# Suffix sums of a stick-breaking attention: 32-bit products, or two rounded passes over high part and rest

### Which function is being tuned?

```python
def stick_breaking(q, k, v, q_pos, k_pos):
    z = jnp.einsum('bqhd,bkhd->bhqk', q, k, preferred_element_type=jnp.float32) * (SB_HEAD_DIM ** -0.5)
    mask = k_pos[None, :] < q_pos[:, None]
    log_beta = jax.nn.log_sigmoid(z)
    log_keep = jnp.where(mask, jax.nn.log_sigmoid(-z), 0.0)
    log_after = lax.cumsum(log_keep, axis=3, reverse=True) - log_keep
    w = jnp.where(mask, jnp.exp(log_beta + log_after), 0.0)
    o = jnp.einsum('bhqk,bkhd->bqhd', w, v.astype(jnp.float32))
    return o.astype(q.dtype)
```

### What was edited?

The block's softplus is split: ScalarE writes its high part, rounded to the narrower 32-bit form that TensorE takes in one pass (`att_high`), and VectorE writes what is left (`att_rest`, over the buffer of the logarithm). This is a new step, `att_split`, one item after the scores. TensorE multiplies both parts with rounded copies of the two matrices, so each 32-bit product becomes two rounded ones; only the first unit of the sample stays as it was. GpSimd adds the previous block's running sum into the new block as soon as that is split (so the sum moves along in `att_b`), and after TensorE's sums it writes the sum's high part and rest (`sum_high`, `sum_rest`) with a copy and a subtraction.

```diff
             job(MIX0 + _s, "att_after", _u)
+    for _u in range(NATT):
+        if att_at(_u) + 1 == _s:
+            job(MIX0 + _s, "att_split", _u)
...
-        att_s = at(take(1024), 2, 512)
+        att_s_off = take(1024)
+        att_s = at(att_s_off, 2, 512)
+
+        def two_heads(name, off):
+            return region(name, off, 1024).rearrange("p (e n) -> p e n", e=2)
+
+        att_rest = [two_heads(f"att_rest{j}", x) for j, x in enumerate(att_a_off)]
+        sum_high = two_heads("sum_high", att_s_off)
+        q3_off = q2_off + PAIRS * T
+        att_high = two_heads("att_high", q3_off)
+        sum_rest = two_heads("sum_rest", q3_off + 1024)
+        neg_l_r = region("neg_l_r", q3_off + 2048, P)
+        neg_ones_r = region("neg_ones_r", q3_off + 2048 + P, P)
...
             def att_after(u):
                 kind, hp, kb = ATT[u]
                 z = zz[u % 2]
-                pe.wait_ge(S["sp_r"], u + 1)
+                pe.wait_ge(S["sp_r"], 2 * u + 2)
                 first = kb == (KB - 1 if kind == "p" else KB)
-                if not first or kind == "d":
-
-                    pe.wait_ge(S["s_sum"], u)
-                b = att_b[u % 2]
-                sums = att_s
+                if not first:
+
+                    pe.wait_ge(S["s_sum"], 2 * u)
+                rest = att_rest[u % 2]
                 if kind == "p":
                     n = SEQ - kb * P
                     for e in range(2):
                         if not first:
-                            pe.matmul(z[:, e, P:n], neg_ones, sums[:, e, 0:n - P],
-                                      start=False, stop=False, skip_group_check=True)
-                        m = pe.matmul(z[:, e, 0:n], neg_l, b[:, e, 0:n],
-                                      start=False, stop=True, skip_group_check=True)
+                            for sums in (sum_high, sum_rest):
+                                pe.matmul(z[:, e, P:n], neg_ones_r, sums[:, e, 0:n - P],
+                                          start=False, stop=False, skip_group_check=True)
+                        for b in (att_high, rest):
+                            m = pe.matmul(z[:, e, 0:n], neg_l_r, b[:, e, 0:n],
+                                          start=False, stop=b is rest, skip_group_check=True)
+                elif first:
+                    w, b = PAIRS * DEC, att_b[u % 2]
+                    for e in range(2):
+                        m = pe.matmul(z[0:DEC, e, 0:w], neg_l[0:DEC, 0:DEC], b[0:DEC, e, 0:w], start=False, stop=True,
+                                      skip_group_check=True)
                 else:
-                    n = P if kb < KB else DEC
                     w = PAIRS * DEC
                     for e in range(2):
-                        if not first:
-                            pe.matmul(z[:, e, 0:w], neg_ones, sums[:, e, 0:w], start=False, stop=False,
+                        for sums in (sum_high, sum_rest):
+                            pe.matmul(z[:, e, 0:w], neg_ones_r, sums[:, e, 0:w], start=False, stop=False,
                                       skip_group_check=True)
-                        m = pe.matmul(z[0:n, e, 0:w], neg_l[0:n, 0:n], b[0:n, e, 0:w], start=False, stop=True,
-                                      skip_group_check=True)
+                        for b in (att_high, rest):
+                            m = pe.matmul(z[:, e, 0:w], neg_l_r, b[:, e, 0:w], start=False, stop=b is rest,
+                                          skip_group_check=True)
                 m.then_inc(S["zw_r"], 1)
...
+                act.wait_ge(S["consts"], 7)
+                act.activation(neg_l_r, neg_l, ACT.Copy)
+                act.activation(neg_ones_r, neg_ones, ACT.Copy)
...
+            def att_split(u):
+                act.wait_ge(S["sp_r"], 2 * u + 1)
+                if u > 0:
+                    act.wait_ge(S["zw_r"], u)
+                act.activation(att_view(att_high, u), att_view(att_b[u % 2], u), ACT.Copy).then_inc(S["l_r"], 1)
...
-                    dve.wait_ge(S["s_sum"], u - 1)
+                    dve.wait_ge(S["s_sum"], 2 * u - 1)
...
             def att_soft(u):
                 b, ln = att_view(att_b[u % 2], u), att_view(att_a[u % 2], u)
-                dve.wait_ge(S["l_r"], u + 1)
+                dve.wait_ge(S["l_r"], 2 * u + 1)
                 dve.tensor_tensor(b, b, ln, ALU.add).then_inc(S["sp_r"], 1)
+
+            def att_split(u):
+                dve.wait_ge(S["l_r"], 2 * u + 2)
+                dve.tensor_tensor(att_view(att_rest[u % 2], u), att_view(att_b[u % 2], u), att_view(att_high, u),
+                                  ALU.subtract).then_inc(S["sp_r"], 1)
...
-                s, b = att_s, att_b[u % 2]
+                b, before = att_b[u % 2], att_b[1 - u % 2]
+                n, w = (SEQ - kb * P, 0) if kind == "p" else (PAIRS * DEC, PAIRS * DEC)
+                pool.wait_ge(S["sp_r"], 2 * u + 2)
+                if u > 0:
+                    pool.wait_ge(S["s_sum"], 2 * u)
+                if kind == "d" and kb == KB:
+                    pool.memset(b[DEC:P, :, 0:n], 0.0).then_inc(S["s_sum"], 1)
+                elif kb > 0 and (kind == "d" or kb < KB - 1):
+
+                    lo = 0 if kind == "d" else P
+                    pool.tensor_tensor(b[:, :, lo:n], b[:, :, lo:n], before[:, :, 0:n - lo], ALU.add
+                                       ).then_inc(S["s_sum"], 1)
+                else:
+                    pool.sem_inc(S["s_sum"], 1)
                 pool.wait_ge(S["zw_r"], u + 1)
-                if u > 0:
-                    pool.wait_ge(S["s_sum"], u)
-                if kind == "p":
-                    n = SEQ - kb * P
-                    if kb == KB - 1:
-                        pool.tensor_copy(s[:, :, 0:n], b[:, :, 0:n]).then_inc(S["s_sum"], 1)
-                    elif kb > 0:
-
-                        pool.tensor_tensor(b[:, :, P:n], b[:, :, P:n], s[:, :, 0:n - P], ALU.add
-                                           ).then_inc(S["pool_c"], 1)
-                        cnt[0] += 1
-                        pool.wait_ge(S["pool_c"], cnt[0])
-                        pool.tensor_copy(s[:, :, 0:n], b[:, :, 0:n]).then_inc(S["s_sum"], 1)
-                    else:
-                        pool.memset(s[:, :, 0:PAIRS * DEC], 0.0).then_inc(S["s_sum"], 1)
+                if kb > 0:
+                    pool.wait_ge(S["s_sum"], 2 * u + 1)
+                    pool.tensor_copy(sum_high[:, :, 0:n], b[:, :, 0:n]).then_inc(S["pool_c"], 1)
+                    cnt[0] += 1
+                    pool.wait_ge(S["pool_c"], cnt[0])
+                    pool.tensor_tensor(sum_rest[:, :, 0:n], b[:, :, 0:n], sum_high[:, :, 0:n], ALU.subtract
+                                       ).then_inc(S["s_sum"], 1)
                 else:
-                    n = P if kb < KB else DEC
-                    w = PAIRS * DEC
-                    pool.tensor_tensor(s[0:n, :, 0:w], s[0:n, :, 0:w], b[0:n, :, 0:w], ALU.add
-                                       ).then_inc(S["s_sum"], 1)
+                    pool.sem_inc(S["s_sum"], 1)
 
```

More of the change, by code:

```diff
@@ L403, in trunk_and_experts @@
             high_r.append(first_r[:, 2 * s + 1])
-        att_a = [at(take(1024), 2, 512) for _ in range(2)]
+        att_a_off = [take(1024) for _ in range(2)]
+        att_a = [at(x, 2, 512) for x in att_a_off]
         att_b = [at(take(1024), 2, 512) for _ in range(2)]
-        att_s = at(take(1024), 2, 512)
+        att_s_off = take(1024)
[9 more added lines that the diff above has]
+        neg_ones_r = region("neg_ones_r", q3_off + 2048 + P, P)
         xp_off = [take(584) for _ in range(2)]
@@ L1378, in item @@
                         act.wait_ge(S["conv_c"], XT + WT)
-                        act.wait_ge(S["s_sum"], NATT)
+                        act.wait_ge(S["s_sum"], 2 * NATT)
                     if k >= 2:
@@ L1614, in _ @@
                                              state_out, ffn_norm, ffn_turn, split, mix_split, merged_split, params,
-                                             x_norm, u_split)}
+                                             x_norm, u_split, att_split)}
             act.wait_ge(S["pool_c"], 1)
@@ L1883, in ssm_turn @@
                 if t == 0:
-                    dve.wait_ge(S["s_sum"], NATT)
+                    dve.wait_ge(S["s_sum"], 2 * NATT)
                 dve.wait_ge(S["turn_ps"], t + 1)
@@ L2276, in final_norm @@
                                          op0=ALU.mult, op1=ALU.mult).then_inc(S["fin_r"], 1)
-            steps = {f.__name__: f for f in (past_keys, att_scores, att_soft, conv, silu, ssm_turn, lru,
+            steps = {f.__name__: f for f in (past_keys, att_scores, att_split, att_soft, conv, silu, ssm_turn, lru,
                                              lru_scan, ssd_decay, ssd_exp, ssd_mix, ssd_norm, ssd_turn, ffn_norm,
@@ L2410, in lru_weights @@
                                    ).then_inc(S["side_dma"], 16)
-                pool.wait_ge(S["s_sum"], NATT)
```

(1 more changed line is left out.)

### What did one profiled run look like?

The page is one execution under the profiler, slowest core; times in us unless marked ns, Lnnn a source line. Parts: engine busy times, 40 slices in busy tenths (PEclk is TensorE's granted clock), DMA queues, the critical chain, the costliest instruction groups (busy, mean ns, idle before and its releaser), DMA issues.

```text
span 1216.0 us, 17138 instructions
## 1 busy us (share of the span) xinstructions
PE 1126.3 (93%) x6833; PEld 803.8 (66%) x6833; DVE 528.4 (43%) x992; ACT 381.4 (31%) x600; POOL 181.6 (15%) x196
## 2 busy tenths in 40 slices
PE   4999999999999999999999869999999999999994
PEld 4898777777988899999999853443433334343432
DVE  4331767763246465543444541332333323232336
ACT  3323676565547444433431101110111101010103
POOL 4000100211313346542310010000000000000000
PEclk8999999998999999999999859999999999999998
DMA  8279544363322212225263198999999999999982
GB/s 184 74 129 112 45 53 42 47 52 37 61 65 63 78 54 71 61 78 158 87 208 128 64 371 356 426 427 428 427 429 427 427 428 426 430 427 427 428 346 80
DMA packets 94316, 263.16 MB, mean 216 GB/s; under 512 B 5021, under 2 KB 75897, under 8 KB 81961
## 3 DMA queue, kind: packets, MB, share of 16 engines
q1 hardware_dynamic: 87664, 250.36, 61.0%
q0 software_dynamic: 3456, 6.58, 1.5%
q10 hardware_dynamic: 3128, 5.29, 1.2%
HBM read 258.24 MB, written 7.64 MB: 219 GB/s over the span
## 4 chain that ended last, share of the span: by engine, by line
PE 57%; DMA 26%; DVE 8%; ACT 5%; issue 3%; SPq 1%; DVEq 0%; POOLq 0%
DMA arena<-in_w_expert_up 23%; PE za L1149 12%; PE pj L777 11%; PE pj L778 10%; PE pj L779 10%; PE pj L804 2%; DMA ring<-in_w_in 2%; PE zb L1163 2%; DVE arena L1870 1%; DVE arena L1831 1%; DVE arena L1832 1%; ACT arena L1421 1%; ACT arena L1417 1%; PE ms L1076 1%; DVE arena L1845 1%
## 5 line engine op out<-in xcount | busy, mean ns | idle before, releaser
L1149 PE MATMUL za<-arena 128*64 128x512 f32 x1024 | 234.7, 613 | 23.6 <-DMA arena<-in_w_expert_up 21.8
L777 PE MATMUL pj<-u_high_r,ring_r 128*128 128x288 f32 x736 | 224.7, 305 | 0.5 <-ACT arena L1339 0.5
L778 PE MATMUL pj<-u_rest_r,ring_r 128*128 128x288 f32 x736 | 217.3, 295 | 0.0
L779 PE MATMUL pj<-u_high_r,ring_r 128*128 128x288 f32 x736 | 217.3, 295 | 0.0
L1149 PEld LDWEIGHTS za<-arena 128*64 128x64 f32 x1024 | 73.7, 141 | 176.0 <-issue 141.2
L777 PEld LDWEIGHTS pj<-u_high_r,ring_r 128*128 128x128 f32 x736 | 138.7, 189 | 13.4 <-issue 10.2
L778 PEld LDWEIGHTS pj<-u_rest_r,ring_r 128*128 128x128 f32 x736 | 138.8, 189 | 0.6
L779 PEld LDWEIGHTS pj<-u_high_r,ring_r 128*128 128x128 f32 x736 | 138.6, 188 | 0.0
L1710 DVE TENSOR_TENSOR ring_r<-ring,ring_r 128x1024 fp32r<-128x1024 f32 x62 | 78.5, 1271 | 105.5 <-ACT ring_r L1306 105.4
L1163 PE MATMUL zb<-arena 128*64 128x512 f32 x512 | 113.6, 595 | 3.9 <-DMA arena<-in_w_expert_down 1.5
L1163 PEld LDWEIGHTS zb<-arena 128*64 128x64 f32 x512 | 36.1, 137 | 74.3 <-issue 71.5
(11 more groups left out here) (441 smaller groups left out, 2082.3 us busy)
## 6 DMA issues: line engine op xcount, KB each, us to landing
arena<-in_w_expert_gate SPq DMA_DIRECT2D x32, 2048.0 KB, 26.3
arena<-in_w_expert_up SPq DMA_DIRECT2D x32, 2048.0 KB, 17.6
arena<-in_w_expert_down SPq DMA_DIRECT2D x32, 2048.0 KB, 16.7
ring<-in_w_in SPq DMA_DIRECT2D x26, 512.0 KB, 9.1
ring<-in_w_gate SPq DMA_DIRECT2D x24, 512.0 KB, 4.3
arena<-in_x_prompt SPq DMA_DIRECT2D x8, 512.0 KB, 8.8
ring<-in_w_branch_out SPq DMA_DIRECT2D x8, 512.0 KB, 3.4
ring<-in_w_in SPq DMA_DIRECT2D x2, 1024.0 KB, 15.7
```

What stands on the lines that cost most here:

```text
L777: pe.matmul(out, left[0], right[0], start=k == 0, stop=False)
L778: pe.matmul(out, left[0], right[1], start=False, stop=False)
L779: return pe.matmul(out, left[1], right[0], start=False, stop=k == last - 1)
L1149: m = pe.matmul(za[j * BLK:(j + 1) * BLK, b, :], xT[spare][:, k, j * BLK:(j + 1) * BLK], w[:, j * KD + k, :], start=k == 0, stop=k == KD - 1)
```

### How long did it take before?

| | before |
|---|---|
| median of 3 runs (range) | 1218.59 us (1214.49 to 1219.43) |
| the profiled execution's own time | 1217.82 us |
| its span in the profile | 1216.0 us |
| granted TensorE clock, mean | 0.969 |
| busy: PE, PEld | 1126.3 us (93%), 803.8 us (66%) |
| busy: DVE, ACT, POOL | 528.4, 381.4, 181.6 us (43%, 31%, 15%) |
| chain that ended last | PE 57%, DMA 26%, DVE 8%, ACT 5% |

### Did it help?

Run time went up by 2.9%.

| | before | after |
|---|---|---|
| median | 1219.01 us (1214.49 to 1220.05) | 1253.39 us (1249.56 to 1256.61) |
| ratio, 95% interval | | 1.0286 (1.0265 to 1.0307) |
| span of the profiled execution | 1216.0 us | 1254.9 us |
| from the first scores to the first sample scores (16 prompt units) | 121.3 to 276.7: 155.4 us | 122.3 to 309.8: 187.5 us |
| TensorE idle ahead of the sums of these units | 6.2 us, 5 times | 33.8 us, 12 times |

The kernel became slower by 34 us. 32.1 us of the 38.9 by which the span grew lie in the prompt units of the attention. The slices of the page after show it at TensorE, in slices 5 to 10 (125 to 314 us): busy share and granted clock are both lower.

A forecast was written before the change was run, and what follows sets the result against it. It took TensorE to bound the stage, but not alone: the chain through VectorE and ScalarE ends last for the two larger blocks. 16.4 + 6 - 17.6 = about +5 us gave 1224 us, between 1211 and 1237.

The forecast's parts named there:

- What bounds the stage: Attention stage: TensorE bounds it, but idles ahead of the two larger key blocks' sums, where the VectorE and ScalarE chain ends last.
- The shorter passes: TensorE's sums: two rounded passes cost 0.92 ns a column instead of 1.79; about 17.6 us go, counting fully.
- The two steps: ScalarE copy, then VectorE subtraction before the sums: 2.4 and 1.7 us a unit for the larger blocks, 16.4 us in all.
- the held-up convolution: VectorE's order: the subtraction ahead of the convolution delays the next unit's softplus, 1.5 us a round of four units, 6 in all.
- slack: Smaller blocks and the sample's units: claimed to have slack for the added copy and subtraction; no cost was counted for them.
- GpSimd's extra subtraction: On GpSimd: the added subtraction stays off the path; no cost was counted for it.

### Why was the prediction wrong?

The main cause: the change puts a subtraction on VectorE behind a copy on ScalarE, into the chain from each block's softplus to its sums, and ahead of a convolution in VectorE's fixed order. With these two steps alone added to the kernel before, it took 1253.9 us in place of 1218.4, as long as with the whole change (1253.4); with the copy alone it took 1220.0 in place of 1217.7. So the subtraction, with what VectorE idles for the copy, carries some 33 us. With both steps in place and TensorE no longer waiting for the subtraction, the kernel took 1236.9 us: about 16 of the 35.5 us came back, and 19 stayed.

The prediction forecast 1224 us, a loss of 5, with a range of 1211 to 1237; measured were 1253.4, a loss of 34. Point by point:

- *What bounds the stage: the chain through VectorE and ScalarE ends last ahead of the sums of the two larger blocks.* Right. TensorE's idle time ahead of the prompt sums, 6.2 us before, all of it for VectorE's addition, became 33.8, all of it for the new subtraction.
- *The shorter passes save 17.6 us, and this counts fully, since it is all in TensorE's own order.* Wrong, and this step failed first. The rounded passes alone, with no step added and the low parts left out of the sums, took the kernel from 1218.4 to 1213.7 us: 5 us. The size was somewhat off: the sums of a round of four units became shorter by 1.36, 0.87 and 0.40 us for its three larger blocks, 10.5 us over the four rounds, in place of 14. And of the 10.5 only 4.2 came off the prompt units: 4.7 turned into idling (ahead of two of the largest blocks TensorE now waited 3.66 and 3.44 us in place of 2.03 and 1.88), and some 1.7 went with a stretch at half clock behind the first of these gaps. Where an engine already waits for a chain, work taken from it is not a gain in full; the prediction had named these waits and then added the saving up as if there were none.
- *The two steps cost 2.4 and 1.7 us a unit for the two larger blocks, 16.4 us, and the held-up convolution 6, together 22.* Right in kind, too small: the steps alone cost 35.5 us. Idle time ahead of the prompt sums went from 6.2 to 23.1 us, which is 17 and close to the 16.4, in part by luck: the largest blocks got 6.2 us more idling in place of 9.6 (some 2.4 where they had waited 0.2 us before, but 0.7 to 0.8 where they had waited 2), those of 768 elements 7.6 in place of 6.8, and those of 512 elements, for which it took slack for granted, 3.1, in gaps of 0.7 to 0.8 us. The remaining 19 us stand against the 6 for the held-up order: this was the mis-sized term. On TensorE's own timeline of the prompt units, with the steps alone, most of the remainder is half clock: 30.1 us of its work fell into stretches at half clock, where there had been none, which is worth some 15 us, and 2 us more were idle elsewhere. VectorE's order got longer by the subtraction in every unit, 13 us over the 16 prompt units, and by 11.9 us of idling for the copy in 10 of them. Such a delay can move the start of the next unit's softplus; how much of the 19 us is this, and how much the clock by itself, is not shown.
- *GpSimd's extra subtraction stays off the path.* Wrong. No engine waits for its result, but it lies beside the convolution and slows VectorE: the 36 convolution steps took 36.5 us in place of 29.7. The longest of them, 2.26 and 2.27 us in place of 0.82, lie beside that subtraction. Without it the 36 steps took 31.1 us and the changed kernel 1247.4, 6 less.
- *The clock* was left out. TensorE went to half clock, 1.2 GHz, in six stretches of the prompt part, five of them around gaps of 3.8 to 5.5 us; before there were none there. The account of TensorE's own time in the prompt part needs it: 27.6 us more idling ahead of the sums, 2.0 more elsewhere, 14.0 us for the 27.9 us of work done at half clock, and 10.5 us less for the shorter passes give 33.1 us, and 32.1 were measured. The one test of it speaks for a follower rather than a cause: with further products in five of the gaps, the mean clock rose from 0.90 to 0.95, and the kernel took 1251.6 us, hardly less, because TensorE then waited longer for the same subtraction. It is half a test, since half of the loss of clock remained, and it was not made on the kernel with the steps alone.

The terms that were measured alone add up: 35.5 us for the steps, 6 for GpSimd's subtraction and 5 off for the passes make some 37, and the change lost 34.

What stays open: how the 33 us of the subtraction divide between its own length (13 us over the 16 prompt units, 16.6 over all 21), VectorE's idling for the copy, and the half clock; with the steps alone the gaps were shorter, up to 3.3 us, the half clock was still there, and filling them was not tried. The 2 us of the copy alone are net of one stretch at half clock that this kernel lacked behind the prompt units, which themselves took 3.9 us more. No kernel was tried in which the subtraction stands behind the convolution, nor one with the rest formed on another engine. In the kernel in which TensorE didn't wait for the subtraction, the exponential waited for the subtraction in its place, so the 19 us that stayed are not VectorE's order with certainty to the last one.

### What carries over to other kernels?

Work taken from an engine that idles ahead of that very work is worth less than its length; take the gap in front of it off first (here 10.5 us of shorter sums with 6.2 us of gaps ahead of them gave 4.2). A step added to an in-order engine costs its length, plus the idling for its own input, plus what both do to the steps behind it: write down that engine's order from one unit to the next, and see whether the loop still fits into the time that the busiest engine leaves. A copy on an engine with slack was nearly free here (2 us, 4 in the stage itself), the subtraction that needed its result on the next engine was not (33 us).

### What did the runs show of the hardware?

- VectorE can be stopped by GpSimd for a whole instruction. A copy of 128x3 elements took 1.27 us, from 151.50 us on, beside a GpSimd addition of 128x512 that had started at 151.47 and took 1.28; before, two such copies together took 0.24 (at 144.03). Single convolution steps took up to 2.27 us in place of 0.82. The Trainium skill, in "SBUF — State Buffer", section "Who interferes with whom", states that the two engines share a pair of ports, and that in the modes in which VectorE uses that pair, for which copies can qualify, whoever issues first has it for the whole instruction while the other is blocked. The trace agrees for the copy: it ends with the addition, at 152.77 against 152.75 us.
- Rounded passes at full clock: a product of 256 columns followed the one before after 0.12 us (341.06 to 341.18), where the 32-bit product of the same shape took 0.43 us (305.73 to 306.16). So two passes cost 0.24, and a sample unit of four such products 1.05 us in place of 1.82. In the largest block two passes in place of one cost 0.57 of the time (1.84 of 3.20 us).
- The granted clock at full and at half: the eight passes of one largest block took 1.84 us at full clock (215.48 to 217.32) and 3.29 at half (169.12 to 172.41).
